# Row sums in column tiles for two chunks, and early weight loads on ScalarE's DMA queue

### Which function is being tuned?

```python
c_act = jax.nn.silu(c)
mod = c_act @ w_ada[l] + b_ada[l]                    # (1, 2048) @ (2048, 6 * 2048)
sh1, sc1, g1, sh2, sc2, g2 = [m[:, None, :] for m in jnp.split(mod, N_MOD, axis=-1)]
h = rms_norm(x, norm1_w[l]) * (1.0 + sc1) + sh1
proj = h @ w_in[l]                                   # (256, 2048) @ (2048, 7168)
...
x = x + g1 * y_mix
h = rms_norm(x, norm2_w[l]) * (1.0 + sc2) + sh2
...
```

### What was edited?

In chunks 3 and 4 (the last two), TensorE takes the pieces of rows 0 to 7 in place of three pieces spread over the chunk, and VectorE takes rows 8 to 15 (eight pieces in place of thirteen). Each of these eight pieces is one float32 product of 512 columns: the stationary operand is 128 x 32, with silu(c) in its first column and zeros in the rest, and the four pieces of a batch go to four column tiles, that is to PSUM partitions 0, 32, 64 and 96; the second batch is added to the first. ScalarE copies the resulting 128 x 512 bank to `rowsum`, and `chunk_columns` adds its columns by products with ones, as it does those of `acc_c`. Separately, the loads of weight units 4 to 24 are issued by ScalarE, on its own queue, between its other operations, and no longer by SyncE among the pieces. The bytes moved are the same.

```diff
-PE_TILES = ((2, 5, 8, 11), (2, 5, 8, 11), (2, 7, 12), (3, 7, 11), (3, 7, 11))
-PE_AFTER = ((0, 1, 3, 4), (0, 1, 3), (0, 1, 3), (0, 1, 1))
+PE_TILES = ((2, 5, 8, 11), (2, 5, 8, 11), (2, 7, 12), tuple(range(8)), tuple(range(8)))
+BY_ROWS = 3
+PE_AFTER = ((0, 1, 3, 4), (0, 1, 3))
+ROWS_AFTER = {2: (0, 1), 3: (0, 1)}
...
-LOADS_AT = ((3, 7, 11, 15, 15, 15), (3, 7, 11, 15, 15, 15), (3, 7, 11, 15, 15, 15), (5, 10, 15))
...
             for m in range(CHUNKS - 1):
-                v = U0[m] + RING
                 for r in range(KT):
                     load_first((m + 1) * KT + r)
-                    for _ in range(LOADS_AT[m].count(r)):
-                        load_in(v)
-                        v += 1
...
+            gp.memset(csil32[:], 0.0).then_inc(s_csil32, 1)
...
+            act.wait_ge(s_csil32, 1)
+            act.activation(csil32[:, :, 0], ps[0][:, 0:16], ACT.Silu).then_inc(s_csil32, 1)
...
+            def chunk_rows(c):
+                act.wait_ge(s_pcp, sum(i < (c + 1) * KT for i in PC_OF_PE))
+                if c > BY_ROWS:
+                    act.wait_ge(s_red, c)
+                act.activation(rowsum[:], ps[6 + c % 2], ACT.Copy).then_inc(s_rows, 1)
...
+            def load_early(v):
+                act.wait_ge(s_lo, v - RING + 1)
+                n, j = unit_of(v)
+                name, g = GROUPS[n]
+                col = COLUMN[name] + g * UW
+                src = w_in[j * UK * P:(j + 1) * UK * P, col:col + UW].rearrange("(k p) n -> p k n", p=P)
+                act.dma_start(wraw[:, v % RING], src).then_inc(s_w[v % RING], 16)
+            u = RING
             for v in range(LATER):
                 first_hi(v)
+                while u < U0[-2] + RING and u < v + RING + (v - 1 in U0):
+                    load_early(u)
+                    u += 1
                 for n in range(CHUNKS):
                     if v == U0[n] + 1:
+                        if n >= BY_ROWS:
+                            chunk_rows(n)
                         chunk_hi(n)
...
+            def first_rows(c, batch):
+                if batch == 0:
+                    pe.wait_ge(s_csil32, 2)
+                    pe.wait_ge(s_redc, c - 1)
+                for r in range(4 * batch, 4 * batch + 4):
+                    i, q = c * KT + r, r % 4 * 32
+                    pe.wait_ge(s_pc[i % PC_RING], (i // PC_RING + 1) * 16)
+                    pe.matmul(ps[6 + c % 2][q:q + 32, :], csil32[:, r, :], pc[:, i % PC_RING, :, 0:CHUNK[c] * P],
+                              start=(batch == 0), stop=(batch == 1), skip_group_check=True, tile_position=(0, q)).then_inc(s_pcp, 1)
             def chunk_columns(c):
+                if c >= BY_ROWS:
+                    pe.wait_ge(s_rows, c - BY_ROWS + 1)
+                    for k in range(2 * CHUNK[c]):
+                        pe.matmul(ps[6 + c % 2][:, k:k + 1], rowsum[:, k * P:(k + 1) * P], ones[:, 0:1], start=(k == 0), stop=False,
+                                  skip_group_check=True)
                 pe.wait_ge(s_pcd, sum(i < (c + 1) * KT for i in PC_OF_DVE))
...
+                    if m + 1 < BY_ROWS:
+                        for r, at_ in zip(PE_TILES[m + 1], PE_AFTER[m]):
+                            if u - U0[m] == at_:
+                                first_piece((m + 1) * KT + r)
+                    else:
+                        for batch, at_ in enumerate(ROWS_AFTER[m]):
+                            if u - U0[m] == at_:
+                                first_rows(m + 1, batch)
...
-                if r == 0:
+                if r == (len(PE_TILES[c]) if c >= BY_ROWS else 0):
...
-                    if c + 1 < CHUNKS and e % 2:
+                    if c + 1 < BY_ROWS and e % 2:
                         first_piece((c + 1) * KT + e // 2)
```

More of the change, by code:

```diff
@@ L240, in build @@
         acc_c = at(Z + 94 * K, "acc_c", [2, 2, CT * P])
+        csil32 = at(Z + 102 * K, "csil32", [KT, 32])
+        rowsum = at(Z + 76 * K, "rowsum", [UW])
         htmp0 = at(Z + 48 * K, "htmp0", [4, SEQ])
@@ L335, in build @@
         s_pcp = sem("s_pcp")
+        s_rows = sem("s_rows")
+        s_csil32 = sem("s_csil32")
         s_pcd = sem("s_pcd")
@@ L1237, in _ @@
                     m = max(m for m in range(CHUNKS) if U0[m] <= u)
-                    for r, at_ in zip(PE_TILES[m + 1], PE_AFTER[m]):
-                        if u - U0[m] == at_:
-                            first_piece((m + 1) * KT + r)
+                    if m + 1 < BY_ROWS:
[6 more added lines that the diff above has]
+                                first_rows(m + 1, batch)
                     if u - U0[m] == SUM_AFTER[m]:
```

### Where does the old version spend its time?

One profiled execution on the slowest core, in us unless ns is written; L12 is line 12 of the kernel. 1 busy time (PEld: TensorE's weight loads), 2 busy tenths in 40 slices (PEclk: granted clock), 3 DMA queues, 4 the chain that ended last, 5 costly groups with the idle time before them and its releaser, 6 DMA issues.

```text
span 1291.3 us, 20752 instructions
## 1 busy us (share of the span) xinstructions
PE 1254.3 (97%) x7190; PEld 1106.8 (86%) x7190; DVE 991.0 (77%) x1286; ACT 619.1 (48%) x884; POOL 50.3 (4%) x98
## 2 busy tenths in 40 slices
PE   5899899999999999999999999999999999999997
PEld 5888899998988888888888888888888888888886
DVE  4788799999998889788788788879677766545454
ACT  3335565555656645554444444444444444434342
POOL 0000100031130000000000000000000000000000
PEclk9789899999999999999999999999999999999999
DMA  9999788888798899667777777777666676555553
GB/s 338 386 386 349 272 310 276 279 283 293 244 322 288 296 357 370 241 245 245 244 229 237 232 237 233 231 241 218 191 192 183 191 268 215 191 193 193 194 195 115
DMA packets 155988, 329.44 MB, mean 255 GB/s; under 512 B 11493, under 2 KB 20438, under 8 KB 155026
## 3 DMA queue, kind: packets, MB, share of 16 engines
q1 hardware_dynamic: 152352, 318.49, 74.1%
q0 software_dynamic: 3280, 9.66, 2.2%
q10 hardware_dynamic: 290, 0.44, 0.1%
HBM read 322.77 MB, written 4.19 MB: 253 GB/s over the span
## 4 chain that ended last, share of the span: by engine, by line
PE 89%; DMA 4%; DVE 3%; issue 2%; ACT 1%; SPq 1%; DVEq 0%; ACTq 0%
PE bank L1296 25%; PE bank L1304 13%; PE bank L1360 6%; PE bank L1361 6%; PE bank L1359 6%; PE bank L1041 5%; PE bank L1043 5%; PE bank L1042 5%; PE bank L1028 4%; PE bank L1030 4%; PE bank L1031 4%; DMA pc<-in_w_ada 3%; DVE acc_c L1455 2%; DMA wraw<-in_w_out 1%; PE bank L998 1%
## 5 line engine op out<-in xcount | busy, mean ns | idle before, releaser
L681 ACT ACTIVATE whi<-wraw 128x1024 fp32r<-128x1024 f32 x408 | 424.8, 1059 | 576.6 <-PE bank L1304 239.2
L1443 DVE TENSOR_TENSOR wlo<-wraw,whi 128x1024 fp32r<-128x1024 f32 x403 | 489.9, 1221 | 243.2 <-ACT whi L681 242.0
L1296 PE MATMUL bank<-h,whi 128*128 128x512 f32 x1400 | 334.3, 391 | 0.2 <-DVE h L1728 0.2
L1296 PEld LDWEIGHTS bank<-h,whi 128*128 128x128 f32 x1400 | 257.2, 188 | 50.4 <-issue 0.6
L1304 PEld LDWEIGHTS bank<-h,wlo 128*128 128x128 f32 x1400 | 179.6, 191 | 6.9
L1304 PE MATMUL bank<-h,wlo 128*128 128x256 f32 x1400 | 181.7, 283 | 0.0
L1028 PE MATMUL bank<-h,whi 128*128 128x256 f32 x512 | 148.7, 290 | 5.2 <-DVE h L1468 5.2
L1030 PE MATMUL bank<-h,whi 128*128 128x256 f32 x512 | 145.7, 285 | 0.0
L1031 PE MATMUL bank<-h,wlo 128*128 128x256 f32 x512 | 145.7, 285 | 0.0
L1359 PE MATMUL bank<-whi,act_hi 128*128 128x512 f32 x336 | 130.8, 389 | 0.0
L1360 PE MATMUL bank<-wlo,act_hi 128*128 128x512 f32 x336 | 130.8, 389 | 0.0
(11 more groups left out here) (250 smaller groups left out, 1328.3 us busy)
## 6 DMA issues: line engine op xcount, KB each, us to landing
wraw<-in_w_up SPq DMA_DIRECT2D x176, 512.0 KB, 3.8
araw<-in_w_ada SPq DMA_DIRECT2D x128, 512.0 KB, 5.3
wraw<-in_w_in SPq DMA_DIRECT2D x112, 512.0 KB, 4.9
wraw<-in_w_down SPq DMA_DIRECT2D x88, 512.0 KB, 3.7
pc<-in_w_ada SPq DMA_DIRECT2D x48, 512.0 KB, 11.5
wraw<-in_w_out SPq DMA_DIRECT2D x32, 512.0 KB, 6.3
pc<-in_w_ada SPq DMA_DIRECT2D x32, 256.0 KB, 6.8
x<-in_x SPq DMA_DIRECT2D x2, 1024.0 KB, 7.8
```

The source lines that it names most:

```text
L681: act.activation(whi[:, slot], wraw[:, slot], ACT.Copy).then_inc(s_hi, 1)
L1296: pe.matmul(ps[bank0 + f], whi[:, (ph.unit0 + j) % RING, k, f * P:(f + 1) * P], h[:, kk].rearrange("p a t -> p (a t)"), start=(kk == 0), s ...
L1443: dve.tensor_tensor(wlo[:, slot], wraw[:, slot], whi[:, slot].bitcast(F32), ALU.subtract).then_inc(s_lo, 1)
```

### How long did it take before?

| | before |
|---|---|
| median of three runs | 1294.17 us |
| the profiled execution, its own time | 1293.13 us |
| its span | 1291.3 us |
| TensorE busy | 1254.3 us (97%) |
| VectorE busy | 991.0 us (77%) |
| ScalarE busy | 619.1 us (48%) |
| mean granted TensorE clock | 0.986 |
| share of TensorE in the chain that ended last | 89% |

### What happened to the run time?

New time over old: 1.0026, so close to no change.

The kernel became slower: 1297.41 us (median of 18 runs, 1295.9 to 1300.37) against 1294.28 us for the kernel before (18 runs beside them). The ratio is 1.0026, 95% interval 1.0020 to 1.0032, so 2.6 to 4.1 us were lost.

The account below looks back on a forecast made before the run. The prediction took the kernel as bound by transfers up to about 135 us, leaving the tail: -1.5 - 2.3 and a little back, about -3.5 us, gave 1290.7 us, range 1285.5 to 1297.

Parts of the forecast that it names:

- moving the weight loads to another queue can reorder arrivals but hardly end them earlier; I give it nothing: Weight loads, up to about 135 us: same bytes, so the new queue was given no gain.
- Up to about 135 us the kernel is bound by its transfers: Stretch from 60 us: DMA engines busy in every slice at 320 to 390 GB/s, so only the tail could gain.
- The row products: TensorE, last two chunks: 7.7 us at half overlap, plus 1.9, less 5.7: 4 us more, mostly inside idle time.
- the rival: Row products one behind the other, 15 us; TensorE gets 11.6 us more; kernel near 1298 us; slower by over 0.2%: 0.23.
- The gain at the tail: VectorE, last chunks: eight pieces instead of thirteen; its end moves from 137.5 to about 136 us, 1.5 us earlier.
- The 2.3 us that the sum expected from a higher clock: TensorE, the unit after the last sums: with less idle time the clock may hold, saving 2.3 us.

### Why was the prediction wrong?

- **The main cause.** The kernel lost 3.1 us because the weight loads on ScalarE's queue overtake the pieces of w_ada that the first chunks wait for. (A weight unit is a block of w_in of 512 KB; a piece is 128 rows of a chunk's columns of w_ada, and a chunk's shift and scale need all its 16 pieces.) With the loads moved alone the kernel took 1297.02 us against 1293.98; with the row products alone 1293.45 against 1293.98. And with one queue as before, but units 7, 8 and 9 issued among chunk 1's last pieces and not behind them, it took 1296.55 against 1293.85: the order is enough, in a single chunk.

- **The step that failed: "moving the weight loads to another queue can reorder arrivals but hardly end them earlier; I give it nothing".** The sum looked at where the transfers end, about 135 us, and took order for free as long as the bytes are the same. But each chunk's shift and scale need its last piece, and TensorE has no units to run until they come. On the old queue units 7 to 9 stood behind chunk 1's last piece. On ScalarE's queue a unit landed 7.6 us after its issue in place of 11.4, and the pieces took 14.4 us in place of 11.4, at the same 386 to 387 GB/s. Three units of 512 KB are 1.57 MB, 4.1 us at that rate. VectorE waited 6.1 us for pieces in that chunk (1.6 before).

- **What the delay became.** In chunk 1, VectorE's last piece ended 4.1 us later (71.2 us against 67.1), and the column sums behind it started 3.5 us later. TensorE had been idle for 3.2 us and its granted clock was 0.50 there, the lower of its two levels (1.2 GHz), where it had been 0.94: the sums took 3.6 us and not 2.0. Together 5.1 us. The next chunk gave 2.0 us of it back, mainly because VectorE's two waits for pieces in chunk 2 (1.25 and 0.52 us before) fell away. Behind that there was no such wait left to give up, since before the change too VectorE waited for no piece after 93 us. With one queue and only chunk 1's order changed, chunks 2, 3 and 4 are each 3.1 us late; with the loads moved alone 3.2, 4.1 and 4.1 us. From the moment when VectorE reads the last chunk's sums to the end, the traces of the kernel before, of the changed kernel, of the loads moved alone and of the order alone all take 1151.8 to 1151.9 us, so the delay at that moment is the loss.

- **"Up to about 135 us the kernel is bound by its transfers".** This step failed too. The DMA engines are busy that long (with one slice at 239 GB/s, under the 320 to 390 that the prediction read), but before the change the last wait for a piece in the chain that ended last is over at 91.4 us, and from there to 137.5 us VectorE's accumulation is the chain's largest part (28.7%). With the order alone, chunk 4's sums follow chunk 2's by 39.93 us, before by 39.91: VectorE sets that pace, and an early delay stays. The loads are close behind it: with the row products alone, which take work off VectorE, it waited 2.30 us for the first of its pieces in chunk 4. Nor did the loads end at 135 us with the whole change: there is a hole at about 109 to 116 us and they trail to 141 us, because SyncE waited 18.3 us between 100 and 140 us for row products to give pieces' buffers back.

- **The row products.** Their price was forecast at 7.7 us for sixteen, with half an overlap, and 15 us if they ran one behind the other, which was also the way to the other side. They cost 1.0 us for a batch of four, 4.0 us in all; with the two sets of column products of `rowsum` (1.05 us each) that is 6.1 us, about what the six pieces of 0.95 us took. TensorE's work is unchanged, and the rival was not what made the kernel slower; that its 1298 us lie near the 1297.41 measured is chance. The Trainium skill says in "TensorE: Matmul & The Clock Gate", Part 3: Packing small matmuls, that products in different column tiles run concurrently; this trace agrees, with eight instructions of 0.6 us in 1.06 us. A single product that ran alone took 1.02 us for its two instructions.

- **The gain at the tail.** VectorE's end was forecast 1.5 us earlier. With the row products alone TensorE's last column sums started 1.2 us earlier (136.29 us against 137.53): the mechanism and its size were right. The 2.3 us that the sum expected from a higher clock brought nothing. With the row products alone TensorE still idles before these sums (0.8 and 1.6 us), and its granted clock is 0.50 in the last of them and in most of the unit that follows, as before. With the whole change it was 1.00 in the sums and the first six matmuls of that unit, and both together took 4.9 us in place of 7.0; but from VectorE's reading of these sums to the end it took 1151.8 us, against 1151.9 before, so none of it reached the end. What the row products alone brought to the kernel's time is 0.5 us, and its interval includes zero.

- **What stays open.** With both parts, the last pieces of the last chunk are issued only after the first batch of row products. Alone, the row products don't show a loss, and moving that batch ahead of chunk 3's sums changed nothing in the time (1297.4 us), since the batch then waited for its own pieces. So whether this wait takes away the 1.2 us that the row products bring alone is not shown. With the whole change chunk 3 came 1.4 us later than with the loads moved alone (127.37 us against 125.96), and the last chunk only 0.2 us later (143.70 against 143.53). The chain shows what chunk 3 waited for: ScalarE's copy of the row sums stood behind a weight load that ScalarE could issue only when VectorE had made the low part of an earlier unit, and started at 124.73 us, where with the row products alone it started at 118.67. With the units of each chunk's end issued by SyncE behind its pieces again, chunk 1 was in time (70.05 us), but the kernel still took 1297.56 us; that units 10 to 12 then overtake pieces of chunk 2 is a reading made afterwards. A second queue with an order that keeps every piece ahead was not run.

The Trainium skill says in "DMA: Bandwidth & Descriptors", Issuing engines are not separate DMA queues, that transfers started by different engines run on the same 16 DMA engines and interleave. This case agrees: 386 GB/s with one queue and 387 with two between 41 and 70 us. What that does to the order is the loss shown here.

### What carries over to other kernels?

Where work waits for transfers, the order of the bytes is the schedule: a load moved to a second queue no longer stands behind what was issued before it, so ask which of the queued transfers is needed first and what the overtaking bytes cost at the measured rate. Read this in the stage where the overtaken data is awaited, not at the end of the transfers. A delay there reaches the end when the engine behind it has no wait for data left to give up, as VectorE behind chunk 2 here.

### What did the runs show of the hardware?

- Four float32 products of 512 columns in four column tiles, eight instructions of 0.6 us each, took 1.00 to 1.07 us together; a single one, two instructions, took 1.02 us where it ran alone.
- While loads of 512 KB took 14.4 us (median) to land on one queue, those on another took 7.6 us, at the same total rate.
- After 3.2 us of idle time TensorE's sixteen column-sum instructions took 3.6 us at a granted clock of 0.50; without the idle time 2.0 us at 0.94.
